# Expert SwiGLU activation: the second bank of sums in two halves, each with its own wait in the down product

### Which function is being tuned?

```python
def expert_block(args):
    rows, e = args
    gu = x[rows] @ wgu[e] + bgu[e]              # (rows, 1024) @ (1024, 2048)
    gt, up = jnp.split(gu, 2, axis=-1)
    gt = jnp.minimum(gt, SWIGLU_LIMIT)          # 7.0
    up = jnp.clip(up, -SWIGLU_LIMIT, SWIGLU_LIMIT)
    return ((up + 1.0) * gt * jax.nn.sigmoid(SWIGLU_ALPHA * gt)) @ wd[e] + bd[e]
```

### Which lines change?

Bank 0 is treated as before. The activation of bank 1 (bias, minimum, clamp, product, sigmoid, last product) is done twice, each time over two of the four k tiles, so that the ten VectorE instructions on it have half the elements of the five before, and ScalarE runs two sigmoids of half size. The transpose out of PSUM stays whole. `down(1)` waits for the first half before its k steps 4 and 5 and for the second half before its steps 6 and 7. Counters go up by three per chunk in place of two. After the activation VectorE transposes the tokens of the next chunk, as before.

```diff
             def down(p, b, i, g):
                 pe.wait_ge(d_in[b][p], 16 * i + 16)
-                pe.wait_ge(a_ok, 2 * g + p + 1)
-                pe.sem_inc(pe_go, 1)
                 for k in range(4 * p, 4 * p + 4):
+                    if k in (0, 4, 6):
+                        pe.wait_ge(a_ok, 3 * g + (0, 4, 6).index(k) + 1)
+                        pe.sem_inc(pe_go, 1)
                     for c in range(BLK):
...
-            def sigmoid(p, g):
-                act.wait_ge(sg_in, 2 * g + p + 1)
-                nc.scalar.activation(sg[p], hx[:, p, 0:4, :], ACT.Sigmoid, scale=1.702).then_inc(sg_ok, 1)
+            def sigmoid(p, j0, n, part, g):
+                act.wait_ge(sg_in, 3 * g + part + 1)
+                nc.scalar.activation(sg[p][:, j0:j0 + n], hx[:, p, j0:j0 + n, :], ACT.Sigmoid, scale=1.702).then_inc(sg_ok, 1)
...
+            def turn_sums(p, g):
+                v.wait_ge(bank_mm, 2 * g + p + 1)
                 v.transpose(gs[:, p], ps[:, p, 0:256]).then_inc(gu_ev, 1)
-                v.wait_ge(gu_ev, q + 3)
-                TT(h, gs[:, p].rearrange("p (a n) -> p a n", a=8), b, ALU.add).then_inc(t_rd, 1)
+                v.wait_ge(gu_ev, 2 * g + p + 3)
+
+            def activate(p, j0, n, part, e, g):
+                q = 3 * g + part
+                view = lambda a: a.rearrange("p (s j r) -> p s j r", s=2, r=SLOTS)[:, :, j0:j0 + n]
+                h = view(hx[:, p].rearrange("p a r -> p (a r)"))
+                b = biasT[:, ds(e, 1), 8 * p:8 * p + 8].rearrange("p a (s j) -> p (a s) j", s=2)[:, :, j0:j0 + n]
+                TT(h, view(gs[:, p]), b.unsqueeze(3).broadcast_to((128, 2, n, SLOTS)), ALU.add).then_inc(t_rd, 1)
                 v.wait_ge(t_rd, q + 3)
                 TS(h, h, 7.0, None, ALU.min).then_inc(sg_in, 1)
                 v.wait_ge(sg_in, q + 1)
-                TS(h[:, 4:8, :], h[:, 4:8, :], -7.0, 1.0, ALU.max, ALU.add).then_inc(v_own, 1)
+                TS(h[:, 1], h[:, 1], -7.0, 1.0, ALU.max, ALU.add).then_inc(v_own, 1)
                 v.wait_ge(v_own, 2 * q + 1)
-                TT(h[:, 4:8, :], h[:, 4:8, :], h[:, 0:4, :], ALU.mult).then_inc(v_own, 1)
+                TT(h[:, 1], h[:, 1], h[:, 0], ALU.mult).then_inc(v_own, 1)
                 v.wait_ge(v_own, 2 * q + 2)
                 v.wait_ge(sg_ok, q + 1)
-                TT(aT[:, 4 * p:4 * p + 4, :], h[:, 4:8, :], sg[p], ALU.mult).then_inc(a_ok, 1)
+                TT(aT[:, 4 * p + j0:4 * p + j0 + n, :], h[:, 1], sg[p][:, j0:j0 + n], ALU.mult).then_inc(a_ok, 1)
...
-                    activate(0, e, g)
-                    activate(1, e, g)
+                    turn_sums(0, g)
+                    activate(0, 0, 4, 0, e, g)
+                    turn_sums(1, g)
+                    activate(1, 0, 2, 1, e, g)
+                    activate(1, 2, 2, 2, e, g)
```

More of the change, by code:

```diff
@@ L2909, in _ @@
             with act.Fori(0, total) as g:
-                sigmoid(0, g)
-                sigmoid(1, g)
+                sigmoid(0, 0, 4, 0, g)
+                sigmoid(1, 0, 2, 1, g)
+                sigmoid(1, 2, 2, 2, g)
         @block.vector
@@ L2921, in turn_tokens @@
                 v.transpose(xT[:].rearrange("p k r -> p (k r)"), xg[:]).then_inc(x_t, 1)
[L2923 to L2927, removed]
-                v.transpose(gs[:, p], ps[:, p, 0:256]).then_inc(gu_ev, 1)
-                v.wait_ge(gu_ev, q + 3)
-                TT(h, gs[:, p].rearrange("p (a n) -> p a n", a=8), b, ALU.add).then_inc(t_rd, 1)
+            def turn_sums(p, g):
+                v.wait_ge(bank_mm, 2 * g + p + 1)
+                v.transpose(gs[:, p], ps[:, p, 0:256]).then_inc(gu_ev, 1)
+                v.wait_ge(gu_ev, 2 * g + p + 3)
[5 more added lines that the diff above has]
+                TT(h, view(gs[:, p]), b.unsqueeze(3).broadcast_to((128, 2, n, SLOTS)), ALU.add).then_inc(t_rd, 1)
                 v.wait_ge(t_rd, q + 3)
```

### What did one profiled run look like?

One profiled execution on the slowest core, in us unless ns is written; L12 is line 12 of the kernel. 1 busy time (PEld: TensorE's weight loads), 2 busy tenths in 40 slices (PEclk: granted clock), 3 DMA queues, 4 the chain that ended last, 5 costly groups with the idle time before them and its releaser, 6 DMA issues. The chain is left out here.

```text
span 2032.1 us, 51829 instructions
## 1 busy us (share of the span) xinstructions
PE 1616.0 (80%) x20898; PEld 1107.1 (54%) x20899; DVE 918.4 (45%) x2313; ACT 241.3 (12%) x633; POOL 265.7 (13%) x515
## 2 busy tenths in 40 slices
PE   5999988787676658359988689689799889897665
PEld 4888787674453234336655356456466556564321
DVE  3253255557866737744433234234334334333218
ACT  1211211154450000100000000000000000000000
POOL 2000000132024000001111011111111111111030
PEclk8999999695788679569998799889899999998766
DMA  9652100416002435459999999999991989979983
GB/s 333 230 183 64 38 12 20 183 53 269 1 1 75 176 138 216 187 208 411 410 413 414 414 396 396 415 412 411 413 410 63 413 327 413 411 313 411 416 302 125
DMA packets 132048, 533.17 MB, mean 262 GB/s; under 512 B 19611, under 2 KB 36048, under 8 KB 97474
## 3 DMA queue, kind: packets, MB, share of 16 engines
q1 hardware_dynamic: 110426, 474.66, 59.2%
q0 software_dynamic: 19952, 56.76, 7.4%
q10 hardware_dynamic: 1600, 0.79, 0.2%
HBM read 509.20 MB, written 24.95 MB: 263 GB/s over the span
## 5 line engine op out<-in xcount | busy, mean ns | idle before, releaser
L2860 PE MATMUL ps<-wgu,xTm 128*32 128x256 f32 x10112 | 607.5, 398 | 96.2 <-DMA wgu<-in_moe_wgu 84.0
L2860 PEld LDWEIGHTS ps<-wgu,xTm 128*32 128x32 f32 x10112 | 401.2, 115 | 291.5 <-issue 157.1
L2928 DVE STREAM_TRANSPOSE gs<-ps 128x256 f32<-128x256 f32 x158 | 71.1, 450 | 446.6 <-PE ps L2860 446.6
L2873 PE MATMUL ps<-wd,aT 128*32 128x256 f32 x2528 | 163.3, 401 | 77.8 <-issue 44.3
L597 PE MATMUL ps<-hT,w_ring 128*128 128x260 f32 (+2 forms) x768 | 174.9, 389 | 2.0 <-DVE hT L640 2.0
L2873 PEld LDWEIGHTS ps<-wd,aT 128*32 128x32 f32 x2528 | 92.4, 114 | 145.9 <-issue 119.8
L597 PEld LDWEIGHTS ps<-hT,w_ring 128*128 128x128 f32 (+2 forms) x768 | 140.9, 185 | 31.8 <-issue 4.5
L2821 POOL COPY gidx<-rowtok 128x1 int32 (+1 forms) x79 | 14.3, 181 | 825.9 <-DVE xTm L2921 825.9
L2954 DVE COPY orow<-ps 128x256 f32 x79 | 33.6, 425 | 195.9 <-PE ps L2873 195.9
L2905 ACT ACTIVATE ones<-hx 128x128 f32<-128x128 f32 x79 | 24.5, 310 | 747.6 <-DVE hx L2932 747.6
L2817 POOL DMA_INDIRECT xg<-h_dram,gidx x79 | 79.6, 1007 | 64.6 <-POOL gidx L2821 64.6
(11 more groups left out here) (664 smaller groups left out, 1846.0 us busy)
## 6 DMA issues: line engine op xcount, KB each, us to landing
wgu<-in_moe_wgu SPq DMA_DIRECT2D x128, 2048.0 KB, 25.1
wd<-in_moe_wd SPq DMA_DIRECT2D x32, 2048.0 KB, 34.4
room<-in_moe_wd SPq DMA_DIRECT2D x16, 2048.0 KB, 31.9
mixT<-in_moe_wd SPq DMA_DIRECT2D x16, 2048.0 KB, 31.9
ada_ring<-in_w_ada SPq DMA_DIRECT2D x11, 2048.0 KB, 8.9
w_ring<-in_w_in SPq DMA_DIRECT2D x10, 1024.0 KB, 6.1
outbuf<-orow POOLq DMA_DIRECT2D x79, 128.0 KB, 8.1
outbuf<-zD SPq DMA_DIRECT2D x8, 512.0 KB
```

The costliest lines, as they stand in the source:

```text
L2860: m = pe.matmul(ps[32 * c:32 * c + 32, p, 0:256].rearrange("r (s j f) -> r s j f", s=2, j=4), xT[:, k, :], blocks[:, :, p, :, c, :], start ...
L2873: m = pe.matmul(ps[32 * c:32 * c + 32, 6, 0:256], aT[:, k, :], wd[b][k // 4][:, k % 4, 256 * c:256 * c + 256], start=(k == 0), stop=(k == ...
L2928: v.transpose(gs[:, p], ps[:, p, 0:256]).then_inc(gu_ev, 1)
```

### What were the times without the change?

| what | value |
|---|---|
| measured times of three runs | 2030.25, 2032.03, 2032.98 us (median 2032.03) |
| span of the profiled execution | 2032.1 us (beside a time of 2032.03 us) |
| busy over the whole span | TensorE 80%, VectorE 45%, ScalarE 12%, GpSimd 13% |
| matmuls of `gate_up` (line 2860) | 607.5 us busy, 10112 of them; 84.0 us of the idle time before them ended with a DMA of `wgu` |
| matmuls of `down` (line 2873) from `wd` | 163.3 us busy, 2528 of them; 77.8 us idle before them |
| DMA share in 1475 to 1525 us | 1.02 |
| DMA share in 1525 to 1550, 1550 to 1575, 1625 to 1650, 1800 to 1825 us | 0.14, 0.23, 0.63, 0.56 |
| DMA share in 1200 to 1225, 1225 to 1250 us | 0.94, 0.98 |
| DMA share in the other stretches of 25 us from 925 to 1925 us | 1.01 or 1.02 |

### What was expected?

DMA weight loading bounds most stretches of the experts, TensorE some 23 of 79 chunks. There 0.85 us lost against 0.86 saved left 0.01 us per chunk, so no change: 2032.5 us, range 2028.5 to 2037.

### Did it help?

New time over old: 1.0052, so slower.

The kernel became slower: 2043.35 us (median, 2040.06 to 2044.39) against 2031.70 (2030.25 to 2032.98), a ratio of 1.0052 with a 95% interval of 1.0037 to 1.0066. The profiled execution took 2043.95 us and its span is 2042.2 us.

The account below looks back on a forecast made before the run.

Parts of the forecast that it names:

- a loss of 0.85 us (second half later): VectorE, bank 1: the second half of the activation ends 2.52 us after the bias begins, 0.85 later than before.
- a gain of 0.86 (16 matmuls fewer behind it): TensorE, second down product: two k steps are half of 32 matmuls issued in 1.72 us, so 0.86 us are saved.
- VectorE's durations: Bank 1's activation: about 0.22 us per tensor-tensor and 0.20 per tensor-scalar operation of 64 elements, 1.30 us per half.
- The way to slower that the prediction named: VectorE's sequencer can't hide register work, second half 0.25 us late in 23 chunks, about 2038 us; chance of slower 0.12.
- The first half: Bank 1's activation, ahead of the second down product: the first half comes 0.37 us earlier than the whole did.
- The token transpose: VectorE, after the activation: it moves 0.85 us later and still ends before the next chunk wants it.
- some 23 of 79 chunks: Experts: four stretches of about 20 chunks in all, plus two or three in the last expert, where TensorE sets the pace.

### Why was the prediction wrong?

The prediction was "no change": 2032.5 us, range 2028.5 to 2037, with a chance of 0.12 for slower. Measured were 2043.35 us, 0.52% more.

**The main cause.** From the release of the chunk's last wait (that of the down product for VectorE's activation) TensorE takes at least about 1.2 us until the next chunk's first matmul, whatever stands between. Before the change 32 matmuls (1.72 us of issue) lay behind that wait and hid this floor. The change puts the wait 16 matmuls from the end of the chunk (0.86 us), and the rest shows as idle time. With the change it is 1.20 us (release at 3.23, first matmul at 4.43, counted from bank 1's transpose). With the token transpose moved ahead of the second half it is again 1.20 (3.55 to 4.75), though the tokens lay ready 2.46 us sooner than they were loaded. With only 8 matmuls behind the wait it is still about 1.2. With both halves kept but one wait for them ahead of all 32 matmuls there is no gap (1.75 us from release to the next chunk, as before the change). The uncovered part is 0.31 of the 0.40 us by which a chunk grew.

Other waits of the next chunk are met by then (its weights and its bank of sums are ready long before in these stretches), so what remains is the sequencer's own work at the end of one pass of the loop and the start of the next: register arithmetic, a compare and branch, and a wait and a semaphore increment for each of several conditions. The trace has these instructions one by one. With the change, in the chunk whose next first load comes at 1560.36 (line, instruction, count, ns as min/median/max, start in us; L2899 is the loop, L2880 the wait for the tokens, L2856 that for the bank of sums):

```profile
L2899 PEldq ALU_OP  x1: 32/32/32, 1559.3 to 1559.3; - x1
L2899 PEldq COMPARE_BRANCH  x1: 215/215/215, 1559.4 to 1559.4; - x1
L2880 PEldq EVENT_SEMAPHORE  x1: 51/51/51, 1559.8 to 1559.8; - x1
L2856 PEldq EVENT_SEMAPHORE  x1: 51/51/51, 1560.3 to 1560.3; - x1
```

The last wait ended at 1559.20; the end of the loop begins at 1559.32 and the wait for the bank of sums ends at 1560.34, 1.01 us later and 0.02 ahead of the load. The eight instructions between fill 0.52 us of this, the rest lies between their records. The tokens were ready at 1559.47; the wait for them stands 0.06 us behind the instruction before it, as it does in the kernel before, so it stops nothing. In the kernel before, the first and the last of the same eight instructions:

```profile
L2898 PEldq ALU_OP  x1: 32/32/32, 1564.1 to 1564.1; - x1
L2856 PEldq EVENT_SEMAPHORE  x1: 51/51/51, 1565.1 to 1565.1; - x1
```

They take 1.02 us there too (1564.13 to 1565.15), but TensorE issues the 32 weight loads of the down product until 1565.13. So the way around the loop is the same before and after; only its cover is gone. The cover was little more than enough: with 32 matmuls behind the wait the sequencer comes to the end of the loop only 0.51 us after it (0.12 with 16), and is through just as the last of their weight loads ends.

The Trainium skill, "Advanced Engine Details and Errata", section "Sequencer Loop", says that engine instructions are pushed into a queue and that others can be read and queued while a control instruction runs, which fits a floor that is hidden while the queue holds work. In the section "Control Flow Timing" it gives about 51 ns for a branch and 108 ns for a compare and branch. The trace of the change differs: the compare and branch takes about 215 ns in 47 of the 79 passes of the loop over the chunks and about 80 ns in the other 32. By either figure it is a small part of the 1.2 us.

**The sum of a chunk, term by term.** The prediction balanced a loss of 0.85 us (second half later) against a gain of 0.86 (16 matmuls fewer behind it), 0.01 us net.

- VectorE's durations were right. It expected 0.20 and 0.22 us for the operations over 64 elements and 1.30 us for half an activation; the rows show 0.20, 0.22 to 0.23, and 1.31 (1556.59 to 1557.90). The way to slower that the prediction named, lost time in VectorE's sequencer, is not what happened.
- The first half released TensorE 0.31 us earlier (2.02 in place of 2.33), expected 0.37; the second 0.90 later, expected 0.85. The 0.05 is the hand-over, 0.12 us from the end of the last product to the first load in place of 0.07; it is there too in the kernel that has only the new waits.
- The gain of 0.86 us was the step that failed. It took the matmuls behind the last wait for all that lies between that wait and the next chunk. Of 1.75 us between them before, only 0.55 could be saved, down to the floor of 1.20. The missing 0.31 us is the main part of the loss.
- In the gate/up product that follows, bank 0 takes 3.78 us in the mean in place of 3.72, from first matmul to transpose. The two other kernels with a late last wait and a short rest show the same 3.78, all kernels without it 3.72 or 3.73. The records of TensorE's sequencer show where they arise: it comes to the second wait for weights 0.12 to 0.17 us after the semaphore ahead of the first matmul in the chunks with 3.72, and after 0.23, 0.26, 0.29 and 0.35 us in those with 3.80, 3.84, 3.86 and 3.92. Why it stops there, and why stops as long cost nothing in the kernel before (up to 0.28 us, always 3.72), stays open.
- Together 0.05 - 0.01 + 0.31 + 0.06 = 0.41 us; the period grew by 0.40, from 11.26 to 11.66.

**The token transpose.** The prediction said that it moves 0.85 us later and still ends before the next chunk wants it. It moved by 0.86 and is indeed not what the next chunk waits for, but it is the next limit: with the second wait left out, and the half that it guards with it, the next chunk started 0.60 us after the transpose's end and the early first half gained nothing (period 11.28, 11.26 before). Alone, put that late into the kernel before, it costs 0.10 us per chunk (11.36), ratio 1.0017.

**How many chunks count.** The prediction let some 23 of 79 chunks move the end, because in the others the weights set the pace. 11.35 us of loss in the experts at 0.40 per chunk are 28 chunks' worth; the run with one wait gives (0.0086 x 2036.17) / 0.90 = 19.5, the one with the token transpose moved (0.0081 x 2036.64) / 0.72 = 23. The forecast was 23, so this part held in the main. It is also why a loss of 3.6% in a chunk is 0.5% of the whole.

### What carries over to other kernels?

When a wait is moved later or split in a loop whose count is known only at run time, count not only what the data path saves behind it, but whether the work left behind the last wait still covers the engine's way around the loop: here 1.72 us did and 0.86 did not, against a floor of 1.2. A wait whose count has been reached when the engine comes to it cost nothing here (32 weight loads in 1.48 us with such a wait in their middle and without); one that stopped the engine near the end of the loop body took away its lead. Splitting a producer for a consumer that was idle 0.69 us could at best have brought 0.31 here, and the second half then delayed everything that stood behind it on the same engine.

### What did the runs show of the hardware that was not expected?

- TensorE's last wait had a floor behind it of about 1.2 us to the first matmul of the next pass, the same with 16 and with 8 matmuls in between; where TensorE waited for the token transpose instead, the first load followed 0.60 us after its end.
- "issue" in the idle column was not noise: 0.52 us ahead of the gate/up product in the change, 0.55 with the token transpose moved away, none with 32 matmuls behind one wait, in the kernel before and with that wait late. With 32 matmuls released early and the tokens ready late there was one of 0.33 to 0.58 us.
- The copy of the row sums no longer marks the end of the down product. In the change it waits 1.29 us for GpSimd (1560.76, right after the gather's issue at 1560.65), which frees the row buffer only once it has issued the gather that hangs on the token transpose. With the second wait left out it came 4.74 us after bank 1's transpose all the same, as in the change, though the last matmuls had been released 1.2 us sooner. It is off the path, and numbers that took it for TensorE's end missed.
